# Upper half of the feed-forward's residual update on GpSimd instead of VectorE, in a two-layer transformer block kernel

## The chip, the cores and the metric

The kernel runs on all 8 cores of one Trainium2 chip. Each core computes one of the 8 sequences of the batch, from the same weights; no core talks to another. The time of a run is the device time of the slowest core, in microseconds (us). Lower is better.

## The reference, cut to what matters

Two layers are applied to `x`, which has 2048 tokens of width 1024 in each sequence. The mixer (a convolution group, a pooling group, a gated unit and an attention with compressed, selected and windowed keys) is only sketched here; the change is in the last line.

```python
for l in range(DEPTH):                                   # 2 layers
    h = rms_norm(x, pre_mix_norm[l])
    mix = concatenate([y_conv, y_pool, y_sgu, y_nsa])    # each from h @ w_in[l]
    x = x + rms_norm(mix @ w_out[l], post_mix_norm[l])
    h = rms_norm(x, pre_ffn_norm[l])
    f = square(relu(h @ ffn_w1[l]))                      # 1024 -> 4096
    x = x + rms_norm(f @ ffn_w2[l], post_ffn_norm[l])    # 4096 -> 1024
# rms_norm(y, g) = y * rsqrt(mean(y * y) + 1e-6) * g
```

In the compressed attention, `p_cmp = softmax(where(cmp_mask, s_cmp, NEG_INF))`: a query sees only blocks of keys that end before it.

## The kernel before

**Units.** The 2048 tokens are cut in 4 groups of 512, and a group of a layer is a unit: `NU` = 8 units, u = 0 to 7, `g = u % 4`. The mixer of unit u and the feed-forward of unit v = u - 1 are run side by side. A unit has four tiles of 128 tokens (`ti`).

**Order.** There is no scheduler at run time. Every engine has its own program, made of generators (`mixer`, `feed`, `finish`) that yield a due time ahead of each piece of work; `merged` takes the piece with the lowest due time next. An engine then works through its list strictly in that order, so a piece that waits for a semaphore holds everything behind it. Due times are in units: `mt(u, name, k)` is `u - 0.12` plus the place of a piece in the mixer's plan as a fraction of that plan's length, `ft(v, name, k)` the same for the feed-forward (from v + 1 to v + 2), and `xt(v, k)` is `v + 2.055 + 0.02 * k` for tile k's residual update of feed-forward v, so it falls in the early part of mixer unit u = v + 2 and feed-forward v + 1.

**Feed-forward of unit v.** For each of 32 slices n, TensorE multiplies by `ffn_w1` (L1104), ScalarE applies relu (L1361) and VectorE squares it into `fT` (L1870, `V.tensor_tensor(fT, r, r)`). Then come 64 pieces of `ffn_w2` (L1121). Weights stream through `NWS` = 7 slots `ws`, reloaded by DMAs from GpSimd's queue (L782, each a 512 KB piece after the cast to bf16) as soon as TensorE is done with a slot. ScalarE copies the lower 512 columns of the product to `yb`, the upper 512 to `y2` (which lies in the place of `fT[20:28]`), and sums the squares.

**End of unit v (v < 7).** VectorE makes a first guess of the reciprocal root (`nf`), GpSimd refines it (`newton`, 12 small operations on 128x4), and then VectorE does for each tile, at `xt(v, ti)`, two scalings and two additions to `xf`:

```python
V.scalar_tensor_tensor(hi, hi, rs, gpost[:, 1, 512:1024], ...)          # L1901, upper half
fstep(V.scalar_tensor_tensor(yb[:, ti, :], yb[:, ti, :], rs, ...))      # L1902, lower half
fafter()
V.tensor_tensor(xf[:, ti, 512:1024], hi, xf[:, ti, 512:1024], op=ALU.add)   # L1904
V.tensor_tensor(xf[:, ti, 0:512], yb[:, ti, :], xf[:, ti, 0:512], ...)      # L1905
```

Then SyncE's queue stores the tile (L627). Feed-forward v + 1 cannot put relu slices 8 to 11 in `yb` (L1361), nor slice 20 in `fT`, before these are done. Unit 7 has an own path, by ScalarE's root, at the very end.

**GpSimd's list (`pool_program`).** Besides the `ws` reloads it issues the mixer's weights (`wm`, L656 to L666) and half of the shifted copies for the convolution (L745), refines other norms, and masks the compressed attention: for each of four heads h, at `mt(u, "cq", h, 3)`, an `affine_select` on the 512 queries of `PT` (L764). ScalarE makes that tile by an exponential (L1252) from TensorE's scores (L919), and TensorE multiplies it with the values (L926) into sums that VectorE scales (L1673 to L1685). Ahead of this stand two short VectorE chains that TensorE waits for: `kcr` (L1647 to L1656, then L911) and `kcmpT` (L1659, then L919). After it comes the convolution (L943).

Of the kernel before, what the change touches and what calls it, by code (L numbers as in the profile page):

```python
# [16 lines left out]
NG = 4  # L17
# [241 lines left out]
    return v + 2.055 + 0.02 * k if v < NU - 1 else ft(v, "w2", 60 + k, 3)  # L259


def fp(v, name, k, share):

    return ft(v, name, k) + share * (ft(v, name, k, 1) - ft(v, name, k))


def build_program(tables):
# [14 lines left out]
    with ExitStack() as st:  # L282
# [197 lines left out]
        dve_nT = signal("dve_nT")  # L480
        dve_x = signal("dve_x")
        dve_f = signal("dve_f")
        dve_x2 = signal("dve_x2")

        pool_sguw = signal("pool_sguw")
        pool_pc = signal("pool_pc")
        pool_ln = signal("pool_ln")
        pool_step = signal("pool_step")

        def relu_out(v, n):  # L490

# [53 lines left out]
        def sync_program():  # L545
# [75 lines left out]
            def finish():  # L621
                for v in range(NU):
                    for i in range(4):
                        yield xt(v, i) + 1e-3
                        q.wait_ge(*dve_x2.at(v, i))
                        dst = x2_d if v < NG else out_d
                        dma(out=dst[rows(v, i), :], in_=xf[:, i, :]).then_inc(*x2_out[i].inc(v))  # L627
                    if v == NG - 1:
                        dma(out=gpost[:, 1, :], in_=P["post"][1, 1].partition_broadcast(128)).then_inc(*post_in[1].inc(1))
# [7 lines left out]
        def pool_program():  # L637
# [146 lines left out]
            def finish():  # L784
                for v in range(NU - 1):
                    yield ft(v, "w2", 63, 6)
                    q.wait_ge(*dve_bn.at(v, "f"))
                    newton(nf[:, 2], nf[:, 0], nf[:, 1], (v, "f"))

            merged(mixer(), feed(), finish())  # L790


# [335 lines left out]
        def act_program():  # L1128
# [221 lines left out]
            def feed():  # L1350
                for v in range(NU):
                    for n in range(32):
                        yield ft(v, "w1", n, 1)
                        q.wait_ge(*pe_w1.at(v, n))
                        if v and n < 8:
                            q.wait_ge(*(dve_f.at(v, n - 2) if n > 1 else pe_w2.at(v - 1, 63)))
                        elif n >= 4:
                            q.wait_ge(*dve_f.at(v, n - 4))
                            if v and n < 12:
                                q.wait_ge(*dve_x2.at(v - 1, n - 8))  # L1360
                        A.activation(out=relu_out(v, n), in_=ps[:, 4 + n % 4, :], func=AF.Relu).then_inc(*act_relu.inc(v, n))  # L1361
                    for dh in range(2):
                        for ti in range(4):
# [21 lines left out]
        def dve_program():  # L1385
# [471 lines left out]
            def feed():  # L1857
                for v in range(NU):
                    for n in range(32):
                        yield ft(v, "w1", n, 2)  # L1860
                        q.wait_ge(*act_relu.at(v, n))
                        if v:
                            q.wait_ge(*pe_w2.at(v - 1, 63))
                        else:
                            q.wait_ge(*pe_hn.at(0, "ffn", 3))
                            q.wait_ge(*pe_qk.at(1, 2))
                        if v and n == 20:
                            q.wait_ge(*dve_x2.at(v - 1, 3))
                        r = relu_out(v, n)
                        V.tensor_tensor(fT[:, n, :], r, r, op=ALU.mult).then_inc(*dve_f.inc(v, n))  # L1870

            def finish():
# [6 lines left out]
                for v in range(NU):  # L1879
                    last = v == NU - 1  # L1880
                    if not last:
                        yield ft(v, "w2", 63, 5)
                        q.wait_ge(*act_y.at(v, 1, 3))
                        if v:
                            q.wait_ge(*dve_x2.at(v - 1, 3))
                        step(V.scalar_tensor_tensor(nf[:, 2], ssf[:, :, 0], EPS, ssf[:, :, 1], op0=ALU.add, op1=ALU.add))
                        after()
                        guess(nf[:, 2], nf[:, 0]).then_inc(*dve_bn.inc(v, "f"))
                    for ti in range(4):
                        yield xt(v, ti)  # L1890
                        if last:
                            q.wait_ge(*act_sy.at(v, ti, 1))
                            fstep(V.reciprocal(rsf[:, ti:ti + 1], stf[:, ti:ti + 1]))
                            fafter()
                            rs, hi = rsf[:, ti:ti + 1], ps[:, 4 + ti, :]
                        else:
                            q.wait_ge(*pool_ln.at(v, "f"))
                            rs, hi = nf[:, 0, ti:ti + 1], y2[:, ti, :]
                        q.wait_ge(*post_in[1].at(v // NG))
                        q.wait_ge(*xf_in[ti].at(v))  # L1900
                        V.scalar_tensor_tensor(hi, hi, rs, gpost[:, 1, 512:1024], op0=ALU.mult, op1=ALU.mult)  # L1901
                        fstep(V.scalar_tensor_tensor(yb[:, ti, :], yb[:, ti, :], rs, gpost[:, 1, 0:512], op0=ALU.mult, op1=ALU.mult))  # L1902
                        fafter()
                        V.tensor_tensor(xf[:, ti, 512:1024], hi, xf[:, ti, 512:1024], op=ALU.add)  # L1904
                        V.tensor_tensor(xf[:, ti, 0:512], yb[:, ti, :], xf[:, ti, 0:512], op=ALU.add).then_inc(*dve_x2.inc(v, ti))  # L1905
# [79 lines left out]
```

## Time and profile before

| what | us |
|---|---|
| median of 3 timed runs | 1648.18 (1646.86 to 1649.28) |
| the profiled execution's own time | 1643.82 |
| its span, first to last instruction, slowest core (6) | 1642.7 |
| spans of all cores | 1637.3 to 1642.7 |
| TensorE (PE) busy on core 6 | 1542.3 (94% of the span) |
| VectorE (DVE) / ScalarE (ACT) / GpSimd (POOL) busy | 820.0 / 782.6 / 380.2 |

The profile is of one execution, on the slowest core. In it PE is TensorE's matmuls, DVE VectorE, ACT ScalarE, POOL GpSimd and SP SyncE. Times in a row of a timeline are: start, duration, engine, line, operation, tiles, count; in brackets stands the idle time of the engine ahead of it and what ended that.

### The profile page before, as it was taken

How to read it: one execution, taken by the hardware profiler on the slowest of the kernel's cores; microseconds unless marked ns; L12 is line 12 of the kernel's file. 1: busy time of each engine (PE TensorE's matmuls, PEld its weight loads, DVE VectorE, ACT ScalarE, POOL GpSimd, SP SyncE). 2: the span in 40 equal slices, each digit the busy share in tenths (PEclk: the TensorE clock that was granted, in tenths of full speed). 3: DMA queues.
4: the chain of work that ended last, by engine and by line, in shares of the span. 5: the costliest groups of instructions: out<-in, count | busy, mean ns of one | idle time of the engine just before them, and what ended most of it. 6: DMA issues, size and time to landing. Idle time of an engine off the chain costs nothing.

```text
span 1642.7 us, 33001 instructions; the slowest of 8 cores (1637.3 to 1642.7 us)
## 1 busy us (share of the span) xinstructions
PE 1542.3 (94%) x10934; PEld 787.6 (48%) x11120; DVE 820.0 (50%) x1719; ACT 782.6 (48%) x1609; POOL 380.2 (23%) x893
## 2 busy tenths in 40 slices
PE   6688999999999999999999999999999999999996
PEld 3454454545545455454454445554454545544442
DVE  5666742477324862236744486146742477213612
ACT  3355475345753367632455337534476344763311
POOL 3223211152112421014211422014210151001110
PEclk9779999999999999999999999999999999999998
DMA  9999878999959999599999999899996999657993
GB/s 200 164 178 205 144 153 174 175 182 188 208 111 179 188 192 217 107 169 187 210 187 179 165 203 197 168 184 187 195 196 121 172 192 215 100 99 143 199 179 97
DMA packets 89830, 283.70 MB, mean 173 GB/s; under 512 B 13856, under 2 KB 21024, under 8 KB 89408
## 3 DMA queue, kind: packets, MB, share of 16 engines
q0 software_dynamic: 58416, 191.72, 72.6%
q1 hardware_dynamic: 30192, 89.53, 16.5%
q8 instruction: 94, 1.54, 0.4%
q14 instruction: 72, 0.59, 0.1%
q10 hardware_dynamic: 1056, 0.31, 0.1%
HBM read 433.29 MB, written 33.55 MB: 284 GB/s over the span
## 4 chain that ended last, share of the span: by engine, by line
PE 81%; DVE 5%; DMA 5%; issue 4%; ACT 3%; POOL 1%; DVEq 0%; ACTq 0%; POOLq 0%; SPq 0%
PE ps L1104 24%; PE ps L1121 24%; PE ps L1062 6%; PE ps L852 5%; PE ps L832 4%; PE ps L996 4%; PE ps L1016 3%; DMA kwin<-sgu_b 3%; PE ps L994 2%; PE ps L943 2%; DMA wm<-w_feat 1%; PE ps L998 1%; PE ps L898 1%; PE ps L816 1%; DVE ps L1814 1%
## 5 line engine op out<-in xcount | busy, mean ns | idle before, releaser
L1121 PE MATMUL ps<-ws,fT 128*128 128x512 bf16 x1968 | 510.1, 381 | 9.9 <-DMA ws<-ffn_w 5.8
L1104 PE MATMUL ps<-hT,ws 128*128 128x512 bf16 x1971 | 499.8, 384 | 9.2 <-ACT fT L1361 3.4
L782 POOL DMA_DIRECT2D ws<-ffn_w x256 | 139.1, 544 | 901.6 <-PE ps L1121 500.7
L1282 ACT ACTIVATE PT<-ps 128x512 bf16<-128x512 f32 (+3 forms) x544 | 261.0, 494 | 122.1 <-PE ps L1016 97.9
L1104 PEld LDWEIGHTS ps<-hT,ws 128*128 128x128 bf16 x2048 | 177.5, 99 | 183.9 <-issue 22.4
L1121 PEld LDWEIGHTS ps<-ws,fT 128*128 128x128 bf16 x2048 | 180.0, 98 | 167.9 <-issue 12.1
L1870 DVE TENSOR_TENSOR fT<-yb 128x512 bf16<-128x512 f32 x200 | 137.4, 700 | 132.5 <-ACT yb L1361 131.7
L1361 ACT ACTIVATE yb<-ps 128x512 f32<-128x512 f32 x200 | 119.2, 597 | 169.6 <-PE ps L1104 161.5
L1016 PE MATMUL ps<-vaug,PT 128*128 128x65 bf16 x1648 | 139.1, 194 | 2.3 <-DVE RG L1783 2.1
L1016 PEld LDWEIGHTS ps<-vaug,PT 128*128 128x128 bf16 x1648 | 107.2, 98 | 63.0 <-issue 6.4
L852 PE MATMUL ps<-hT,wm 128*128 128x512 bf16 x491 | 115.9, 379 | 5.6 <-DVE qx L1627 1.9
L996 PE MATMUL ps<-qx,kslc 96*128 96x512 bf16 (+3 forms) x320 | 112.6, 352 | 1.0 <-ACT PT L1282 0.6
L832 PE MATMUL ps<-wm,hT 128*128 128x396 bf16 (+1 forms) x512 | 105.5, 337 | 3.9 <-ACT hT L1162 3.6
L1777 DVE RECIPROCAL hden<-ps 128x8 f32<-128x8 f32 x32 | 6.6, 205 | 184.1 <-PE ps L1016 183.9
L1361 ACT ACTIVATE fT<-ps 128x512 f32<-128x512 f32 x56 | 33.5, 598 | 100.0 <-PE ps L1104 84.0
L852 PEld LDWEIGHTS ps<-hT,wm 128*128 128x128 bf16 x504 | 48.6, 98 | 64.5 <-issue 7.2
L994 PE MATMUL ps<-qx,kwin 96*128 96x512 bf16 (+3 forms) x224 | 68.9, 309 | 7.0 <-ACT PT L1282 4.6
L832 PEld LDWEIGHTS ps<-wm,hT 128*128 128x128 bf16 x512 | 49.7, 99 | 50.1 <-issue 9.8
L1447 DVE RECIPROCAL rsm<-stm 128x1 f32<-128x1 f32 x68 | 11.1, 163 | 120.2 <-ACT stm L1134 120.0
L998 PE MATMUL ps<-tri,identb 128*128 128x128 bf16 x256 | 58.1, 227 | 0.0
L1305 ACT ACTIVATE hT<-ps 128x1024 bf16<-128x1024 f32 x28 | 28.6, 1020 | 58.2 <-PE ps L1062 58.2
L745 POOL DMA_DIRECT2D RG<-gT x112 | 55.2, 502 | 2.9 <-DVE gT L1620 1.7
(268 smaller groups left out, 1922.2 us busy)
## 6 DMA issues: line engine op xcount, KB each, us to landing
ws<-ffn_w POOLq DMA_DIRECT2D x256, 512.0 KB, 11.2
xm<-x SPq DMA_DIRECT2D x32, 512.0 KB, 12.9
x_d<-xm SPq DMA_DIRECT2D x32, 512.0 KB, 6.4
xf<-x_d SPq DMA_DIRECT2D x32, 512.0 KB, 22.9
xm<-x_d SPq DMA_DIRECT2D x32, 512.0 KB, 18.3
wm<-w_feat POOLq DMA_DIRECT2D x28, 512.0 KB, 11.1
wm<-w_out POOLq DMA_DIRECT2D x28, 512.0 KB, 14.9
x_d<-xf SPq DMA_DIRECT2D x16, 512.0 KB, 10.2
```

Of the source, the lines that this page charges most:

```text
L782: dma(out=ws[:, n % NWS, :], in_=src).then_inc(*ws_in[n % NWS].inc(v, k))
L832: t = T.matmul(ps[:, b0 + i, 0:wid], lhsT=hT[:, c, i * 128:(i + 1) * 128], rhs=w, start=(c == 0), stop=(c == 7))
L852: t = T.matmul(ps[:, b0 + n % 4, :], lhsT=w, rhs=hT[:, c, :], start=(c == 0), stop=(c == 7))
L994: t = T.matmul(ps[:, n % 2, 0:ncol], lhsT=kwin[0:96, kt * 128:(kt + 1) * 128], rhs=qx[0:96, h, c0:c0 + ncol], start=True, stop=not (diag o ...
L996: t = T.matmul(ps[:, n % 2, 0:ncol], lhsT=kslc[0:96, kt * 128:(kt + 1) * 128], rhs=qx[0:96, h, c0:c0 + ncol], start=True, stop=not (diag o ...
L1016: t = T.matmul(ps[:, 2 + h % 2, c0:c0 + 65], lhsT=PT[:, N % NPT, (qt - qlo) * 128:(qt - qlo + 1) * 128], rhs=vaug[:, kt, br, :], start=(fi ...
L1062: t = T.matmul(ps[:, bank, :], lhsT=src[:, cc, i * 128:(i + 1) * 128], rhs=w, start=(c == 0), stop=(c == 7))
L1104: t = T.matmul(ps[:, 4 + n % 4, :], lhsT=w, rhs=hT2[:, c, :], start=(c == 0), stop=(c == 7))
L1121: t = T.matmul(ps[:, 4 + ti, :], lhsT=fT[:, s8 * 4 + c, ti * 128:(ti + 1) * 128], rhs=ws[:, slot, c * 512:(c + 1) * 512], start=(s8 == 0 a ...
L1282: A.activation(out=PT[:, N % NPT, 0:ncol], in_=ps[:, n % 2, 0:ncol], func=AF.Exp, scale=SCALE).then_inc(*act_p.inc(N))
L1361: A.activation(out=relu_out(v, n), in_=ps[:, 4 + n % 4, :], func=AF.Relu).then_inc(*act_relu.inc(v, n))
L1870: V.tensor_tensor(fT[:, n, :], r, r, op=ALU.mult).then_inc(*dve_f.inc(v, n))
```

## The change

For units v < 7, VectorE keeps the scaling and addition of the lower 512 columns of each tile, at the same due times `xt`. The upper 512 columns go to GpSimd: three operations for each tile (scale by the row's factor, multiply by the gain, add to `xf`), each waiting for the one before it. They have due times of their own, `xh(v, ti) = v + 2.1 + 0.035 * ti`, so they stand spread out in GpSimd's list. SyncE stores the tile after both halves, at `xh` instead of `xt`. Waits that stood on the old signal are put on the lower half (`dve_xlo`) or the upper half (`pool_xhi`), as each needs.

```diff
+def xh(v, k):
+
+    return v + 2.1 + 0.035 * k
...
             def finish():
                 for v in range(NU):
                     for i in range(4):
-                        yield xt(v, i) + 1e-3
-                        q.wait_ge(*dve_x2.at(v, i))
+                        yield (xt if v == NU - 1 else xh)(v, i) + 1e-3
+                        if v == NU - 1:
+                            q.wait_ge(*dve_x2.at(v, i))
+                        else:
+                            q.wait_ge(*dve_xlo.at(v, i))
+                            q.wait_ge(*pool_xhi.at(v, i))
...
                     newton(nf[:, 2], nf[:, 0], nf[:, 1], (v, "f"))
+                    for ti in range(4):
+                        yield xh(v, ti)
+                        y, x = y2[:, ti, :], xf[:, ti, 512:1024]
+                        q.wait_ge(*pool_ln.at(v, "f"))
+                        q.wait_ge(*post_in[1].at(v // NG))
+                        q.wait_ge(*xf_in[ti].at(v))
+                        G_.tensor_scalar(y, y, nf[:, 0, ti:ti + 1], None, op0=ALU.mult).then_inc(*pool_step.inc())
+                        q.wait_ge(*pool_step.last())
+                        G_.tensor_tensor(y, y, gpost[:, 1, 512:1024], op=ALU.mult).then_inc(*pool_step.inc())
+                        q.wait_ge(*pool_step.last())
+                        G_.tensor_tensor(x, y, x, op=ALU.add).then_inc(*pool_xhi.inc(v, ti))
...
                             if v and n < 12:
-                                q.wait_ge(*dve_x2.at(v - 1, n - 8))
+                                q.wait_ge(*dve_xlo.at(v - 1, n - 8))
...
                         if v and n == 20:
-                            q.wait_ge(*dve_x2.at(v - 1, 3))
+                            q.wait_ge(*pool_xhi.at(v - 1, 3))
...
                         if v:
-                            q.wait_ge(*dve_x2.at(v - 1, 3))
+                            q.wait_ge(*pool_xhi.at(v - 1, 3))
...
                     for ti in range(4):
                         yield xt(v, ti)
-                        if last:
-                            q.wait_ge(*act_sy.at(v, ti, 1))
-                            fstep(V.reciprocal(rsf[:, ti:ti + 1], stf[:, ti:ti + 1]))
-                            fafter()
-                            rs, hi = rsf[:, ti:ti + 1], ps[:, 4 + ti, :]
-                        else:
-                            q.wait_ge(*pool_ln.at(v, "f"))
-                            rs, hi = nf[:, 0, ti:ti + 1], y2[:, ti, :]
                         q.wait_ge(*post_in[1].at(v // NG))
                         q.wait_ge(*xf_in[ti].at(v))
+                        if not last:
+                            q.wait_ge(*pool_ln.at(v, "f"))
+                            fstep(V.scalar_tensor_tensor(yb[:, ti, :], yb[:, ti, :], nf[:, 0, ti:ti + 1], gpost[:, 1, 0:512], op0=ALU.mult, op1=ALU.mult))
+                            fafter()
+                            V.tensor_tensor(xf[:, ti, 0:512], yb[:, ti, :], xf[:, ti, 0:512], op=ALU.add).then_inc(*dve_xlo.inc(v, ti))
+                            continue
+                        q.wait_ge(*act_sy.at(v, ti, 1))
+                        fstep(V.reciprocal(rsf[:, ti:ti + 1], stf[:, ti:ti + 1]))
+                        fafter()
+                        rs, hi = rsf[:, ti:ti + 1], ps[:, 4 + ti, :]
```

## Rows read from the trace of the kernel before

**Rows 1.** The page: span, and busy time of each engine.

```profile
span 1642.7 us, 33001 instructions; the slowest of 8 cores (1637.3 to 1642.7 us)
...
PE 1542.3 (94%) x10934; PEld 787.6 (48%) x11120; DVE 820.0 (50%) x1719; ACT 782.6 (48%) x1609; POOL 380.2 (23%) x893
```

**Rows 2.** Waits of PE: for whom, us in total, times, longest.

```profile
PE ps L1121 <- DMA ws<-ffn_w: 5.8, 4, 2.2
PE ps L919 <- DVE kcmpT L1659: 4.8, 3, 2.4
...
PE ps L926 <- POOL PT L764: 4.4, 9, 2.0
PE ps L911 <- DVE kcr L1656: 4.3, 4, 1.7
...
PE ps L1104 <- ACT fT L1361: 3.4, 4, 1.5
...
PE ps L943 <- DVE oacc L1685: 2.6, 3, 1.4
```

**Rows 3.** Groups of DVE by form: busy us, mean ns, idle before.

```profile
L1901 DVE SCALAR_TENSOR_TENSOR fT<-fT,nf,gpost 128x512 f32<-128x512 f32 x28 | 20.9, 746 | 6.4 <-POOL nf L703 6.3
...
L1904 DVE TENSOR_TENSOR xf<-fT,xf 128x512 f32<-128x512 f32 x28 | 19.4, 692 | 2.9
```

**Rows 4.** Timeline of DVE in mixer unit 2.

```profile
344.61 1.51 DVE L1526 SCALAR_TENSOR_TENSOR mixedT<-tmpA,invp 64x512 bf16<-64x512 f32 x2
...
357.71 0.69 DVE L1870 TENSOR_TENSOR fT<-fT 128x512 bf16<-128x512 f32 x1 [0.89 <-ACT fT L1361]
358.32 0.74 DVE L1901 SCALAR_TENSOR_TENSOR fT<-fT,nf,gpost 128x512 f32<-128x512 f32 x1
...
359.83 0.69 DVE L1904 TENSOR_TENSOR xf<-fT,xf 128x512 f32<-128x512 f32 x1
...
361.15 0.22 DVE L1647 CAST vcmp<-ps 32x64 bf16<-32x64 f32 x1
...
366.49 1.93 DVE L1526 SCALAR_TENSOR_TENSOR mixedT<-tmpA,invp 64x512 bf16<-64x512 f32 x2
```

**Rows 5.** Groups of POOL by form, columns as in rows 3.

```profile
L764 POOL TENSOR_SCALAR_AFFINE_SELECT PT<-PT 128x512 bf16<-128x512 bf16 x8 | 7.7, 988 | 11.6 <-ACT PT L1252 11.6
...
L699 POOL TENSOR_TENSOR nf<-nf 128x4 f32<-128x4 f32 x21 | 4.2, 200 | 3.0
...
L689 POOL TENSOR_SCALAR_AFFINE_SELECT sguwT<-sguwT 128x512 bf16<-128x512 bf16 x2 | 1.3, 646 | 9.0 <-DMA kwin<-sgu_b 9.0
```

**Rows 6.** Timeline of POOL in mixer unit 2.

```profile
359.37 0.53 POOL L782 DMA_DIRECT2D ws<-ffn_w  x1 [2.64 <-PE ps L1104]
365.88 4.02 POOL L764 TENSOR_SCALAR_AFFINE_SELECT PT<-PT 96x512 bf16<-96x512 bf16 x4 [5.98 <-ACT PT L1252]
```

**Rows 7.** Timeline of POOL in mixer units 4 and 5: the four masks.

```profile
786.99 3.21 POOL L764 TENSOR_SCALAR_AFFINE_SELECT PT<-PT 32x512 bf16<-32x512 bf16 x4 [3.79 <-ACT PT L1252]
...
962.61 4.18 POOL L764 TENSOR_SCALAR_AFFINE_SELECT PT<-PT 64x512 bf16<-64x512 bf16 x4 [3.80 <-ACT PT L1252]
```

**Rows 8.** Timeline of PE in mixer units 4 and 5: products with the values.

```profile
789.72 0.29 PE L926 MATMUL ps<-vcmp,PT 32*128 32x65 bf16 x4
...
965.93 0.33 PE L926 MATMUL ps<-vcmp,PT 64*128 64x97 bf16 x4
966.94 0.33 PE L926 MATMUL ps<-vcmp,PT 64*128 64x97 bf16 x4 [0.69 <-POOL PT L764]
```

**Rows 9.** Timeline of POOL at the start of the last feed-forward.

```profile
1518.72 1.14 POOL L782 DMA_DIRECT2D ws<-ffn_w  x2 [0.29 <-issue]
1521.72 0.53 POOL L782 DMA_DIRECT2D ws<-ffn_w  x1 [1.87 <-PE ps L1104]
```

**Rows 10.** Stretches of that time: busy us by engine, granted clock, DMA share, GB/s.

```profile
1520.00:1525.00 5.00, 4.68 (x21) 1.83 (x20) 4.79 (x9) 0.60 (x1) 0.53 (x1) 1.00 0.75 112
1525.00:1530.00 5.00, 2.39 (x11) 1.00 (x12) 4.90 (x9) 1.79 (x3) 0.53 (x1) 1.00 1.05 229
```

More of the change, by code:

```diff
@@ L482, in build_program @@
         dve_f = signal("dve_f")
+        dve_xlo = signal("dve_xlo")
         dve_x2 = signal("dve_x2")
@@ L488, in build_program @@
         pool_step = signal("pool_step")
+        pool_xhi = signal("pool_xhi")
         def relu_out(v, n):
```

## The prediction

> **What bounds the kernel now.** I read the page first: TensorE is busy for 94% of the span, VectorE for half of it, GpSimd for 23% [rows 1]. So VectorE time as such is not worth anything; only what TensorE waits for is. The waits of PE come next [rows 2]. Those that VectorE could shorten are `kcr` (4.3 us, four times), `kcmpT` (4.8 us, three times), `oacc` (2.6 us, three times) and, through ScalarE's relu, 3.4 us at the start of the last feed-forward. That is 15 us, 0.9% of the run, and a ceiling. The same view has two waits on which the change leans from the other side: 4.4 us for GpSimd's masks (nine times, so hardly any slack there), and 5.8 us for `ws` loads.
>
> Then the timelines, in the stretch of the units u = v + 2 in which tiles of unit v are updated. In unit 2 VectorE goes without a pause from the pooling into the four tiles, the last at 358.32, and only then comes to the `kcr` chain at 361.15, for which TensorE waits [rows 4]. GpSimd has gaps of 2.6 and 6 us in the same stretch [rows 6], and in units 4 and 5 one of 3.8 us ahead of the masks [rows 7]. The order of the lists I worked out from the due times.
>
> **What is removed.** For each of 28 tiles VectorE loses a scaling of 0.746 us and an addition of 0.692 us [rows 3]: 1.44 us, less some 0.15 us because the lower addition now follows right behind the scaling that it waits for. Call it 1.3 us a tile, 36 us of VectorE in all. How much reaches TensorE? In unit 2 the square at 357.71 waited for ScalarE, that is for TensorE's own pace [rows 4]; what tiles 0 to 2 save ahead of it becomes idle time, and only the last tile's 1.3 us moves `kcr`. I allow 1.3 us in each of the five units with such a wait: 6.4 us of the 9.1, before GpSimd takes its share.
>
> **What is added, and its price.** Three GpSimd operations on 128x512 f32, each behind the other. The trace has none. Its nearest rows are the mask of 128x512 with one input, 0.646 us where little else ran, and the 128x4 product, 0.200 us [rows 5]. So 0.446 us for 508 columns and one input. One input gives 0.65 us; two inputs that are read one after the other give 0.2 + 2 x 0.446 = 1.09 us. With two pauses of 0.15 us (rows 5: 3.0 us idle over 21) a block of three takes 0.65 + 1.09 + 1.09 + 0.3 = 3.1 us. Bounds: 2.25 us if the second input is free, 5.3 us if each operand costs what a mask costs in company (1.0 us).
>
> The GPSIMD Engine Reference of the Trainium skill (3.1, and 4.1 on choosing an engine) advises against additions on this engine: 4497 ns for two f32 inputs of 2048 columns, about twice VectorE. No row here shows that; a quarter of it is an estimate of 1.12 us, and by it the block is 3.2 us instead of 3.1 us and the sum below grows by 0.1 us.
>
> **The two engines get in each other's way.** Four masks in a row take 4.02 and 4.18 us while VectorE runs [rows 6, 7], 1.0 us each, against 0.646 us [rows 5]. VectorE's L1526, with both inputs in SBUF, takes 1.93 us a pair there against 1.51 us earlier in the unit [rows 4]. I price this at 0.4 us for each GpSimd operation that meets such a VectorE operation. A block in full company is 3.1 + 3 x 0.4 = 4.3 us. The other way round VectorE loses up to the reading time of the GpSimd operations, 0.45 + 0.9 + 0.9 us a tile, which is more than the 1.3 us that it is relieved of: nearly all of VectorE's work in this stretch has two SBUF inputs.
>
> SBUF — State Buffer of the Trainium skill ("Who interferes with whom") says that the later of two such operations blocks until the earlier one is through. By that rule each of the three would wait up to 0.69 us and the block be 5.2 us; the rows agree with the blocking but show 0.4 us, which I use. By the rule the sum would be some 2 us larger, 0.9 us for each of two blocks.
>
> **Where the blocks stand in GpSimd's list.** The masks of unit u are due at u - 0.12 + (45.79 + 0.3 h) / length, where the length of the mixer's plan is 141.09 in unit 4 and 160.29 in unit 5. That gives 4.2048, 4.2070, 4.2091, 4.2112 and 5.1660, 5.1678, 5.1697, 5.1716. The blocks are due at u + 0.100, 0.135, 0.170, 0.205. So in unit 4 the last block, 4.205, falls between masks 0 and 1, and in unit 5 the third, 5.170, between masks 2 and 3.
>
> - Unit 5. Mask 3 ended at 962.61 + 4.18 = 966.8 and TensorE was already waiting 0.69 us for it; ahead of it, from 965.93, it has nothing else in its list [rows 7, 8]. The whole block goes onto TensorE's path. VectorE is idle for part of it, so I take 3.5 us.
> - Unit 4. Mask 1 ended at 786.99 + 2 x 0.80 = 788.6, and its product started at 789.72 [rows 7, 8]: slack 1.1 us. The block costs 3.5 - 1.1 = 2.4 us, and as masks 2 and 3 are moved by as much, about 2.5 us.
> - Units 2, 3, 6, 7. The first two blocks stand ahead of the masks. In unit 2 block 0 can start 2.6 us ahead of the reload at 359.37, and mask 0 is ready at 365.88 [rows 6]: 356.7 + 4 + 0.5 + 4 = 365.2. It just fits; nothing is charged at 3 to 4.3 us a block. With 5.3 us it would end 2 us late.
> - Blocks behind the masks fall where VectorE scales the compressed sums for which the convolution waits (`oacc`). A small product of that chain has two SBUF inputs and can be held for one GpSimd operation, up to 1.1 us. I take 0.5 us in four units, +2 us (0 to 4).
>
> The `ws` reloads that stand behind a block go out up to 4.3 us later. In the mixer units seven slots cover that: TensorE waited for `ws` only 5.8 us in all [rows 2], in the last feed-forward, where no mixer stretches the pace. There the four blocks come between reloads that are due every two slices, with no mixer in between. At 1520 to 1525 the DMA engines have a share of 0.75 and from 1525 on 1.05 [rows 10]: from there the loads set the pace, and TensorE's 3.4 us behind ScalarE are not on the path. A reload at 1521.72 [rows 9] that goes out 2 us later leaves the DMA idle when it could work. I take +1.5 us (0 to 3).
>
> The 28 stores of `xf` move back in SyncE's list with their blocks. Behind a waiting store stand the next loads of `xm` and, far later, of `xf`; neither is named in the waits of PE, and I cost this at nothing. The new waits on `pool_xhi` for slice 20 and for the next guess stand a third of a unit and a unit behind the last block: nothing.
>
> **The sum.** Blocks among masks 3.5 + 2.5 = +6.0. VectorE's relief: 6.4 us at most, of which GpSimd's operations take back more than half, -2.5. Convolution +2.0, last unit +1.5. In all +7.0 us on 1643.82 us, the profiled execution's own time: 1650.8. The median of the timed runs is 4.4 us above that execution, so I predict 1655 us.
>
> **Rivals.**
> - *No change.* The two engines meet rarely. Then the relief is 6.4 us, the convolution and the last unit cost nothing, and the blocks cost 3.1 + 2.0 = 5.1 us: -1.3 us, 1647. Against it stand the masks' 1.0 us. For it, the blocks are spread and VectorE will have more pauses.
> - *Faster.* The second input is free: a block of 2.25 us costs 2.25 + 1.15 = 3.4 us among the masks, and 6.4 us of relief and 1 us at the convolution come back: -4 us, 1644. This decides from blocks below some 2.4 us. Nothing but the lower bound speaks for it.
> - *Much slower.* Blocks of 5 us and more: 5.3 + 4.2 among the masks, masks late in the other four units by 2, 1, 2 and 1 us, convolution 4 and last unit 3, no relief: +22 us, 1671. GpSimd on this width with two inputs is unseen here, so it stays possible.
>
> **How the numbers follow.** The forecast has 0.55, much slower 0.13, no change 0.20, faster 0.12. A difference under 0.2% (3.3 us) can't be told from none. So slower 0.68, same 0.20, faster 0.12. The range takes the forecast with its bounds, the no-change case, the slow half of the faster one and the near side of the much slower one: 1645 to 1667.
>
> **What would show it.** In the changed profile: in unit 5 three GpSimd operations between masks 2 and 3, and TensorE waiting some 3.5 us for L764; in unit 4 the same behind mask 0, 2.5 us; the total of that wait from 4.4 to about 10 us. Waits for `kcr` and `kcmpT` from 9.1 to 6 or 7 us. GpSimd busier by 28 x 3 to 4 us, VectorE's squares longer where they meet it. I am wrong if a block takes under 2.4 us, if `kcr` and `kcmpT` vanish altogether, or if the masks among the blocks are no longer what TensorE waits for.

## The result, and the profile after

The changed kernel takes 1677.84 us (median of 4 runs, 1674.89 to 1679.18), the kernel before 1648.73 us (4 runs, 1646.86 to 1649.41). The ratio is 1.0176, 95% interval 1.0164 to 1.0189: slower by 29 us. Forecast were 1655 us and a range of 1645 to 1667, so the sign was right and the size wrong by a factor of four. In some executions a few cores show a lower granted clock and take longer; the ratios leave such executions out, except in experiment 10, where only the profiled execution was free of this.

The profiled execution of the changed kernel took 1679.02 us. Its page, the lines that answer to [rows 1]:

```profile
span 1677.9 us, 33336 instructions; the slowest of 8 cores (1672.3 to 1677.9 us)
...
PE 1569.4 (94%) x11120; PEld 792.6 (47%) x11120; DVE 832.8 (50%) x1663; ACT 782.3 (47%) x1609; POOL 506.2 (30%) x977
```

VectorE has 56 instructions less and is still busier: 832.8 us against 820.0 us. The two operations of 28 tiles that it gave up come to 40 us [rows 3], so what it kept takes some 53 us longer. This is the first sign that the relief was eaten up on VectorE itself. The waits of PE, which answer to [rows 2] (L948 was L926, L965 was L943, L933 was L911, L941 was L919, L1143 was L1121):

```profile
PE ps L948 <- POOL PT L775: 13.9, 13, 5.5
PE ps L965 <- DVE oacc L1707: 10.8, 4, 2.9
PE ps L1143 <- DMA ws<-ffn_w: 7.1, 6, 2.5
PE ps L933 <- DVE kcr L1678: 5.9, 3, 2.6
...
PE ps L941 <- DVE kcmpT L1681: 4.6, 3, 2.1
...
PE ps L1126 <- ACT fT L1383: 3.3, 3, 1.6
```

The masks went from 4.4 to 13.9 us and `oacc` from 2.6 to 10.8 us. `kcr`, which was to be relieved, went from 4.3 to 5.9 us, and `kcmpT` stayed. The new groups on GpSimd (busy us, mean ns, idle before; [rows 5] has no such operation):

```profile
L806 POOL TENSOR_SCALAR fT<-fT,nf 128x512 f32<-128x512 f32 x28 | 48.4, 1729 | 0.9
L810 POOL TENSOR_TENSOR xf<-fT,xf 128x512 f32<-128x512 f32 x28 | 40.3, 1441 | 4.0
L808 POOL TENSOR_TENSOR fT<-fT,gpost 128x512 f32<-128x512 f32 x28 | 36.5, 1305 | 4.2
```

With two pauses of 0.15 us a block takes 1.73 + 1.31 + 1.44 + 0.3 = 4.8 us. Now the two engines side by side in mixer unit 2, GpSimd first, then VectorE (start us, us, idle before in brackets; compare [rows 4, 6]):

```profile
364.64 1.27 POOL L808 TENSOR_TENSOR fT<-fT,gpost 128x512 f32<-128x512 f32 x1
366.05 1.53 POOL L810 TENSOR_TENSOR xf<-fT,xf 128x512 f32<-128x512 f32 x1
...
381.15 1.26 POOL L808 TENSOR_TENSOR fT<-fT,gpost 128x512 f32<-128x512 f32 x1
```

```profile
364.70 1.75 DVE L1917 SCALAR_TENSOR_TENSOR yb<-yb,nf,gpost 128x512 f32<-128x512 f32 x1
366.56 1.57 DVE L1919 TENSOR_TENSOR xf<-yb,xf 128x512 f32<-128x512 f32 x1
...
381.21 1.23 DVE L1699 TENSOR_TENSOR cden<-gsig,cden 128x16 f32<-128x16 f32 x1
```

VectorE's scaling (0.75 us when alone) begins 0.06 us after GpSimd's product and ends at 366.45, 0.54 us after that product's end at 365.91: it did its work afterwards. GpSimd's addition began at 366.05, ran into the scaling, and took 0.26 us more than the 1.27 us of an undisturbed product. VectorE's addition (0.69 us) then ended 0.55 us after GpSimd's, at 368.13. The two engines let each other through by turns, an instruction at a time. The product of 128x16 (0.18 us in units 4 and 5) took 1.23 us and ended with GpSimd's product, at 382.4; behind it stands `oacc`.

This is no single case. On the slowest core 40 of VectorE's operations with two inputs in SBUF began under a product or an addition of GpSimd. All 40 ended behind it, and 34 of them took over 0.25 us longer than usual. Of the 19 that had one of their two inputs in PSUM (the tile `ps`) instead, none grew by more than 0.02 us, though they ran under the same operations.

In unit 5 one block stands between masks 2 and 3, as forecast. GpSimd, then PE:

```profile
980.14 3.27 POOL L775 TENSOR_SCALAR_AFFINE_SELECT PT<-PT 64x512 bf16<-64x512 bf16 x3 [2.10 <-ACT PT L1274]
983.41 2.50 POOL L806 TENSOR_SCALAR fT<-fT,nf 128x512 f32<-128x512 f32 x1
986.06 1.26 POOL L808 TENSOR_TENSOR fT<-fT,gpost 128x512 f32<-128x512 f32 x1
987.46 1.26 POOL L810 TENSOR_TENSOR xf<-fT,xf 128x512 f32<-128x512 f32 x1
988.67 0.61 POOL L775 TENSOR_SCALAR_AFFINE_SELECT PT<-PT 64x512 bf16<-64x512 bf16 x1
```

```profile
989.43 0.48 PE L948 MATMUL ps<-vcmp,PT 64*128 64x97 bf16 x4 [5.54 <-POOL PT L775]
```

Last, two of the waits' ends and the stretches around them (us, PE busy with its instructions, granted clock, DMA share, GB/s):

```profile
369.59 0.17 PE L933 MATMUL ps<-identb,kcr 32*64 32x32 bf16 x1 [2.65 <-DVE kcr L1678]
```

```profile
369.90:373.30 3.40, 3.40 (x8) 0.50 1.05 182
...
987.70:994.50 6.80, 5.07 (x15) 0.50 0.96 205
994.50:998.00 3.50, 3.50 (x73) 1.00 1.04 224
```

TensorE waited 2.65 us for `kcr` up to 369.59 and 5.54 us for the mask up to 989.43, and around the end of each wait the granted clock was 0.50, 1.2 GHz instead of 2.4, for 3.4 and 6.8 us. In the profile's clock records, from 300 us on, such stretches sum up to 29.4 us before and 58.0 us after in the mean of the eight cores (36.6 and 60.4 us on the slowest core of each). In that mean PE's idle time from 300 us on grew from 41.1 to 59.6 us. So of the 34.7 us between the mean spans of the two profiled executions, 18.5 us are idle time, and the 28.6 us more at half clock account for at most 14.3 us, since half a stretch is the most that half speed can lose.

### The profile page after: what moved, and what is told of

It is laid out like the page before. It is cut to its first block, busy times and chain, and to the rows that moved or that the text cites. A ratio compares the mean times of both kernels' runs of the same rounds, so it can differ in the third digit from the quotient of the medians.

```text
span 1677.9 us, 33336 instructions; the slowest of 8 cores (1672.3 to 1677.9 us)
## 1 busy us (share of the span) xinstructions
PE 1569.4 (94%) x11120; PEld 792.6 (47%) x11120; DVE 832.8 (50%) x1663; ACT 782.3 (47%) x1609; POOL 506.2 (30%) x977
## 4 chain that ended last, share of the span: by engine, by line
PE 77%; DVE 7%; DMA 6%; issue 5%; ACT 3%; POOL 2%; DVEq 0%; ACTq 0%; POOLq 0%; SPq 0%
PE ps L1143 24%; PE ps L1126 21%; PE ps L1084 6%; PE ps L874 5%; PE ps L854 4%; PE ps L1018 4%; PE ps L1038 3%; DMA kwin<-sgu_b 3%; DMA ws<-ffn_w 2%; PE ps L1016 2%; PE ps L965 2%; DVE fT L1892 1%; PE ps L1020 1%; DMA wm<-w_feat 1%; PE ps L838 1%
## 5 line engine op out<-in xcount | busy, mean ns | idle before, releaser
L1143 PE MATMUL ps<-ws,fT 128*128 128x512 bf16 x2048 | 524.8, 381 | 7.1 <-DMA ws<-ffn_w 7.1
L1126 PE MATMUL ps<-hT,ws 128*128 128x512 bf16 x2048 | 521.0, 388 | 3.4 <-ACT fT L1383 3.3
L1143 PEld LDWEIGHTS ps<-ws,fT 128*128 128x128 bf16 x2048 | 179.9, 98 | 170.5 <-issue 15.3
L1892 DVE TENSOR_TENSOR fT<-yb 128x512 bf16<-128x512 f32 x200 | 142.3, 726 | 128.8 <-ACT yb L1383 127.9
L1469 DVE RECIPROCAL rsm<-stm 128x1 f32<-128x1 f32 x68 | 11.1, 163 | 122.5 <-ACT stm L1156 122.4
L1892 DVE TENSOR_TENSOR fT<-fT 128x512 bf16<-128x512 f32 x56 | 48.1, 869 | 31.7 <-ACT fT L1383 31.2
## 6 DMA issues: line engine op xcount, KB each, us to landing
ws<-ffn_w POOLq DMA_DIRECT2D x256, 512.0 KB, 10.8
x_d<-xf SPq DMA_DIRECT2D x16, 512.0 KB, 14.3
```

Of the source, the lines that this page charges most:

```text
L1126: t = T.matmul(ps[:, 4 + n % 4, :], lhsT=w, rhs=hT2[:, c, :], start=(c == 0), stop=(c == 7))
L1143: t = T.matmul(ps[:, 4 + ti, :], lhsT=fT[:, s8 * 4 + c, ti * 128:(ti + 1) * 128], rhs=ws[:, slot, c * 512:(c + 1) * 512], start=(s8 == 0 a ...
```

## The experiments

**Theory** at the outset: the blocks cost by what they do to the two lists, masks late behind a block and VectorE's chains late because GpSimd shuts VectorE out. **Rivals:** the place of the work in the unit, whichever engine does it; the mere length of a block in GpSimd's list; TensorE's clock after a wait. Ratios are those to the kernel before, run on the same chip, with 95% intervals; a part in a thousand is 1.65 us.

**1. The relief by itself.** The upper half is left out in units 0 to 6, on both engines (so it is neither scaled nor added).

```diff
-                        G_.tensor_scalar(y, y, nf[:, 0, ti:ti + 1], None, op0=ALU.mult).then_inc(*pool_step.inc())
...
-                        G_.tensor_tensor(x, y, x, op=ALU.add).then_inc(*pool_xhi.inc(v, ti))
```

> The upper half's scaling and addition is left out altogether for units 0 to 6 (neither VectorE nor GpSimd does it, so the upper half of x is not updated there); SyncE stores at the old due times. This is the relief of VectorE alone, with nothing added on GpSimd. Theory A (the loss of the change lies in GpSimd's blocks): at or a little below the kernel before, 1637 to 1646 us; the waits for kcr and kcmpT, 9.1 us before, fall to under 4 us, and so does the time at half clock after them. Rival B (the shift itself, for instance the new waits between the lower scaling and addition and the later order, costs): it stays above 1660 us.

Measured 1634.07 us, ratio 0.9938 (0.9925 to 0.9950): 10.2 us faster than before, and below the range of theory A. Waits of PE:

```profile
PE ps L936 <- POOL PT L774: 4.8, 14, 0.7
PE ps L929 <- DVE kcmpT L1669: 3.3, 3, 2.0
PE ps L953 <- DVE oacc L1695: 3.3, 4, 1.1
...
PE ps L921 <- DVE kcr L1666: 0.8, 2, 0.4
```

The wait for `kcr` is all but gone; `kcr` and `kcmpT` together are 4.1 us. So VectorE's two operations were worth 10.2 us, and GpSimd's blocks cost 39 us against that.

**2. No block among the masks.** The two blocks that fell between masks in units 4 and 5 are due behind the last mask.

```diff
+    if (v, k) in ((2, 3), (3, 2)):
+        return mt(v + 2, "cq", 3, 4)
```

> The change, but block 3 of mixer unit 4 and block 2 of mixer unit 5 are due right behind the last mask instead of among the masks; nothing else is moved. Theory A: TensorE's two waits of 3.8 and 5.5 us for the masks go, and with them the 3.4 and 6.8 us at half clock behind them (1.7 and 3.4 us of work lost): 9 to 14 us less than the change, about 1665 us. Rival B (GpSimd's work slows VectorE wherever it stands): under 5 us less.

Measured 1668.51 us, 1.0148 (1.0134 to 1.0162): some 5 us come back of the 9.3 us that PE waited at these two places, as rival B expected (under 5 us) and not theory A (9 to 14 us). The masks are back at 4.6 us, but

```profile
PE ps L967 <- DVE oacc L1709: 17.2, 6, 5.0
```

`oacc` had 10.8 us in the change, and `kcr` and `kcmpT` grew too, from 10.5 to 15.1 us together. The delay was moved on more than it was removed.

**3. The clock.** Matmuls whose result nobody uses fill six of the long waits (9 to 24 each), so that TensorE does not stand still.

```diff
+            def fill(bank, n):
+                for _ in range(n):
+                    T.matmul(ps[:, bank, :], lhsT=identb[:], rhs=hT2[:, 0, :], start=True, stop=True)
...
+                fill(0, {2: 11, 6: 11}.get(u, 0))
```

> The change, with extra products of 128x512 on TensorE, into a bank that is overwritten afterwards, in the six places where it waits over 2 us for kcr (units 2, 6: 11 each), kcmpT (units 3, 7: 9 each) and the masks (unit 4: 16, unit 5: 24), so that it does not stand idle there; the waits themselves stay. Theory A (behind such a wait TensorE runs at half clock, and that is a large part of the loss): the stretches at half clock behind these six places, 27 us in all, go, which gives back up to 13.6 us: 1664 to 1669 us. Rival C (only the length of the waits counts): 1676 to 1680 us, no change or a little slower.

Measured 1668.57 us, 1.0150 (1.0136 to 1.0164). Stretches at half clock sum up to 31.5 us instead of 58.0 us in the mean of the cores, which could give 13 us at the most. By the ratio some 4 us came, and the intervals just touch. By the time itself it is 9.3 us, within theory A's range, but the kernel before ran some 4 us faster in this comparison too. The filling can hardly have cost much of its own: it took 18.3 us in place of six waits that come to 18.8 us in the change. So taking that half clock away gave back 4 to 9 us of the 13 us that it could, and what the rest of it costs stays open.

**4. The blocks later.** For the tiles of unit v, blocks due 0.26 to 0.40 of a unit into unit v + 2 instead of 0.10 to 0.21, the waits of the next normalization split by tile, and unit 6 on VectorE as before.

```diff
-    return v + 2.1 + 0.035 * k
+    return v + 2.26 + 0.045 * k
```

> The blocks of units 0 to 5 are due at v + 2.26 + 0.045 ti, behind the masks and the compressed sums, with the wait of slices 20, 22, 24 and 26 split by tile; unit 6, whose blocks fall in the last feed-forward, is left to VectorE as before. Theory A: none of the blocks is in front of anything that TensorE waits for, and VectorE's relief is kept: 1638 to 1646 us, at or below the kernel before. Rival B (contention with VectorE costs wherever the blocks stand): 1660 us or more.

Measured 1661.76 us, 1.0109 (1.0095 to 1.0123). `kcr` and `oacc` are back at 2.6 and 3.6 us and the masks at 4.7 us, but a wait stands where the change has none of that size:

```profile
PE ps L982 <- DVE tmpA L1736: 9.0, 4, 2.8
```

Another chain of VectorE is held up there, and 1661.76 us is what rival B expected. Neither of the places tried, here and in experiment 2, made GpSimd's blocks free.

**5. Writes instead of operations.** Six writes of zero to the slice take the place of the three operations (the upper half is neither scaled nor added).

```diff
-                        G_.tensor_scalar(y, y, nf[:, 0, ti:ti + 1], None, op0=ALU.mult).then_inc(*pool_step.inc())
...
+                        for _ in range(5):
+                            G_.memset(y, 0.0).then_inc(*pool_step.inc())
...
+                        G_.memset(y, 0.0).then_inc(*pool_xhi.inc(v, ti))
```

> The change with the three operations of each block replaced by six fills of the same 128x512 place on GpSimd, at the same due times and in the same chain of waits: a block of about the same length that writes to SBUF and reads nothing (the upper half of x is not updated for units 0 to 6). Theory A (a GpSimd operation that reads SBUF and a VectorE operation with two inputs in SBUF hold each other up, and this makes most of the loss): VectorE is as free as with the relief alone, the waits for oacc and kcr fall below 4 us each, the masks stay late; 1642 to 1654 us. Rival Q (the blocks cost by their places in GpSimd's list, whatever they do): 1668 us or more.

Measured 1643.36 us, 0.9997 (0.9987 to 1.0006): as before, 9.7 us above experiment 1, and as theory A expected, down to the waits. The masks are as late as in the change, and `oacc` has only 3.4 us:

```profile
PE ps L947 <- POOL PT L775: 13.0, 14, 3.7
```

A write takes 0.53 us and a block 3.8 us, so length and kind are both changed here; experiments 6 to 8 part them. VectorE's chain to `kcr` in unit 2 is undisturbed:

```profile
360.02 0.69 DVE L1891 TENSOR_TENSOR fT<-fT 128x512 bf16<-128x512 f32 x1 [1.03 <-ACT fT L1382]
360.63 0.75 DVE L1916 SCALAR_TENSOR_TENSOR yb<-yb,nf,gpost 128x512 f32<-128x512 f32 x1
361.48 0.69 DVE L1918 TENSOR_TENSOR xf<-yb,xf 128x512 f32<-128x512 f32 x1
...
362.96 0.17 DVE L1677 TENSOR_TENSOR kcr<-ctmp 32x16 bf16<-32x16 f32 x1
```

**6. Longer writes.** As 5, but eight writes: a block of 5.0 us, the change's own length.

```diff
-                        for _ in range(5):
+                        for _ in range(7):
```

> The same 24 early places and the four at the end, but each block is eight GpSimd writes of zero into the 128x512 slice of fT in place of the three operations (the upper half is neither scaled nor added): eight at 0.52 to 0.53 us with 0.1 us between them make a block of about 4.9 us, the length of the change's own block, without one read of SBUF. Theory (VectorE is held by GpSimd's two-input operations; length and place matter only where a mask stands behind a block): like the six writes plus at most the masks of units 4 and 5, 1.2 us of block each, ratio 0.999 to 1.004, waits on oacc and kcr together under 6 us. Rival (the length of the blocks in GpSimd's list is what costs): ratio 1.010 to 1.018, as the change.

Measured 1656.39 us, 1.0070 (1.0057 to 1.0083), above the range that the theory gave and below that of the rival.

```profile
PE ps L947 <- POOL PT L775: 22.8, 16, 5.2
...
PE ps L932 <- DVE kcr L1677: 1.7, 3, 0.9
```

Length alone costs mainly through one wait, the masks, which are now late in all six units; `kcr` and `oacc` stay under 2 us together. It gives 21.7 us above experiment 1, where the change has 39 us: length is a cause, but not the only one.

**7. One input from SBUF.** Each block is three scalings by the row factor (product and addition left out).

```diff
-                        G_.tensor_tensor(y, y, gpost[:, 1, 512:1024], op=ALU.mult).then_inc(*pool_step.inc())
+                        G_.tensor_scalar(y, y, nf[:, 0, ti:ti + 1], None, op0=ALU.mult).then_inc(*pool_step.inc())
```

> The same places; each block is three scalings of the slice by its row factor (the product with the weight and the addition are left out), 1.57 to 1.73 us each as in the change, so a block of about 5 us that reads SBUF with one input. Theory (only operations with two inputs from SBUF shut VectorE out: in the trace of the change VectorE's two-input operations that began under the scaling grew by 0.15 us in the mean, those under the product and the addition by 1.0): ratio 1.000 to 1.006, the waits on oacc and kcr back near those of the eight writes. Rival one (any GpSimd operation that reads SBUF holds VectorE): 1.013 to 1.022. Rival two (the length alone): the same as the eight writes, whatever those give.

Measured 1669.75 us (two executions, 1669.67 and 1669.83 us), 1.0151 (1.0131 to 1.0170). By the number this is what rival one expected, and the theory missed it. The trace shows a mixture. The scalings took 1.73, 1.75 and 1.75 us, a block 5.5 us and more, and the largest wait is that of the masks again:

```profile
PE ps L948 <- POOL PT L775: 25.2, 15, 5.4
```

But that is only 2.4 us more than in experiment 6, and the kernel is 13 us slower than that one. `ws` waits add 3.1 us, and `kcr`, `kcmpT` and `oacc` together 4.4 us (10.0 against 5.6 us), so VectorE's chains are late too, if less than in the change (21.3 us). The rest lies in stretches at half clock, which are 10.7 us longer in the mean of the cores, at most 5.3 us of work. GpSimd and VectorE in the same stretch:

```profile
361.66 1.57 POOL L808 TENSOR_SCALAR fT<-fT,nf 128x512 f32<-128x512 f32 x1 [0.17 <-POOL fT L806]
363.40 1.73 POOL L810 TENSOR_SCALAR fT<-fT,nf 128x512 f32<-128x512 f32 x1 [0.17 <-POOL fT L808]
```

```profile
361.71 1.19 DVE L1917 SCALAR_TENSOR_TENSOR yb<-yb,nf,gpost 128x512 f32<-128x512 f32 x1
363.00 0.69 DVE L1919 TENSOR_TENSOR xf<-yb,xf 128x512 f32<-128x512 f32 x1
```

VectorE's scaling grew by 0.44 us and was through at 362.90, before GpSimd's ended at 363.23; its addition did not grow at all. Of the 127 operations with two inputs in SBUF that began under a scaling, 29 grew by over 0.25 us, by 0.50 us at most. So a scaling by a row factor disturbs VectorE far less than a product does, but not nothing, and it takes long itself. How the 13 us divide between the two isn't shown.

**8. Two inputs from SBUF.** GpSimd makes only the product and the addition (the scaling is left out): a block of 2.9 us, shorter than that of experiment 5.

```diff
-                        G_.tensor_scalar(y, y, nf[:, 0, ti:ti + 1], None, op0=ALU.mult).then_inc(*pool_step.inc())
-                        q.wait_ge(*pool_step.last())
```

> The same places; GpSimd leaves the scaling by the row factor out and makes only the product with the weight and the addition (1.27 to 1.44 us each): a block of 2.8 us, shorter than the six writes (3.76 us first start to last end, ratio 0.9997) and far shorter than the eight (5.04 us, 1.007). Theory (two causes: the length of a block, which makes the masks late, and the hold of its two-input operations on VectorE, which makes kcr, kcmpT and oacc late): the first is gone, the second stays as far as two operations of a block make it, ratio 1.003 to 1.012, with waits on oacc, kcr and kcmpT above 15 us together and on the masks under 8. Rival (the length alone decides): at most what the six writes give, 0.995 to 0.999, with few such waits.

Measured 1677.47 us, 1.0180 (1.0166 to 1.0194): all of the change's loss, and more than the theory's range allowed. The same stretch as in experiment 5, GpSimd, then VectorE:

```profile
365.04 1.28 POOL L806 TENSOR_TENSOR fT<-fT,gpost 128x512 f32<-128x512 f32 x1
366.46 1.54 POOL L808 TENSOR_TENSOR xf<-fT,xf 128x512 f32<-128x512 f32 x1
```

```profile
362.76 1.75 DVE L1890 TENSOR_TENSOR fT<-fT 128x512 bf16<-128x512 f32 x1
364.44 2.45 DVE L1915 SCALAR_TENSOR_TENSOR yb<-yb,nf,gpost 128x512 f32<-128x512 f32 x1
366.99 1.56 DVE L1917 TENSOR_TENSOR xf<-yb,xf 128x512 f32<-128x512 f32 x1
...
369.34 0.17 DVE L1676 TENSOR_TENSOR kcr<-ctmp 32x16 bf16<-32x16 f32 x1
```

From the square's start to that of `kcr`'s last product it takes 6.6 us here and 2.9 us in experiment 5. The scaling at 364.44 had begun 0.60 us ahead of GpSimd's product, by the recorded starts, and still ended 0.57 us behind it. That happened to 13 of the 20 such operations of VectorE that began ahead of a product or addition, by less than their own usual time, here, and to none of 17 in the change, where a scaling comes first in each block. It can be a reason why two operations lose as much as the change's three. Waits of PE:

```profile
PE ps L931 <- DVE kcr L1676: 13.7, 5, 4.3
PE ps L963 <- DVE oacc L1705: 10.7, 3, 5.4
PE ps L939 <- DVE kcmpT L1679: 7.0, 3, 2.6
PE ps L946 <- POOL PT L775: 6.4, 6, 3.0
```

The three of VectorE sum up to 31 us, and the masks are hardly late. With 3.8 us of writes the ratio is 0.9997, with 2.9 us of two-input operations 1.0180. That rules out length alone as the cause, and place in GpSimd's list alone too, since both stand at the same places.

**9. The addition alone on GpSimd**, one operation of 1.33 us for each slice; VectorE scales as before.

```diff
-                        G_.tensor_scalar(y, y, nf[:, 0, ti:ti + 1], None, op0=ALU.mult).then_inc(*pool_step.inc())
...
+                            V.scalar_tensor_tensor(y2[:, ti, :], y2[:, ti, :], nf[:, 0, ti:ti + 1], gpost[:, 1, 512:1024], op0=ALU.mult, op1=ALU.mult)
```

> GpSimd makes only the last of the three operations, the addition to x (1.27 us); VectorE scales the upper half in one operation as before the change. Theory A: VectorE is relieved of 0.69 us a tile and held for 1.27 us at most, and the masks are late by 1.3 us instead of 4.5: about a quarter to a third of the loss, 1648 to 1658 us. Rival Q: only the two places among the masks count, 1645 to 1650 us.

Measured 1658.39 us (two executions, 1659.80 and 1656.98 us), 1.0083 (1.0064 to 1.0102), just above theory A's range. The masks cost 3.0 us, `kcr`, `kcmpT` and `oacc` together 28.6 us. A single short operation a slice is enough for half of the loss.

**10. Three two-input operations.** The scaling is written as a product with the row factor repeated over the columns.

```diff
+                        G_.tensor_tensor(y, y, nf[:, 0, ti:ti + 1].to_broadcast([128, 512]), op=ALU.mult).then_inc(*pool_step.inc())
```

> The change with the scaling by the row's factor made as a product with that factor broadcast along the row, instead of an operation with a scalar from SBUF, which took 1.57 us alone. If such a product costs the 1.27 us of the others, a block is 0.3 us shorter: 2 to 6 us less than the change. If a broadcast input is read as slowly as the scalar, nothing.

```profile
L806 POOL TENSOR_TENSOR fT<-fT,nf 128x512 f32<-128x512 f32 x28 | 30.1, 1074 | 0.4
```

The operation is shorter by 0.66 us in the mean, and yet the kernel is not the 2 to 6 us faster that were expected. The five executions together give 1701.78 us, 1.0348 (1.0332 to 1.0365); the profiled one alone took 1685.92 us, 1.0250 times the kernel before, which is above the change as well. `kcr` has 11.3 us there, `oacc` 14.1 us. Here the first operation of a block has two inputs too.

**11. The same place on VectorE.** The upper half goes back to VectorE, in two operations, but at the due times of the change's blocks.

```diff
+                        yield xh(v, ti)
...
+                        V.scalar_tensor_tensor(y, y, nf[:, 0, ti:ti + 1], gpost[:, 1, 512:1024], op0=ALU.mult, op1=ALU.mult).then_inc(*dve_ustep.inc())
...
+                        V.tensor_tensor(x, y, x, op=ALU.add).then_inc(*dve_xhi.inc(v, ti))
```

> The upper half on VectorE again, two operations of 0.75 and 0.69 us for each slice, but due where the change has GpSimd's blocks (0.1 to 0.21 of a unit after the unit's end) and with the change's single wait on the fourth slice at tile 20 of the next normalization. Theory (the engine and its hold on the port cost, not the place): each slice puts 1.44 us in front of what is due after it on VectorE, against at least 4.5 us of GpSimd block, ratio 0.997 to 1.003. Rival (the place among the convolution's and the compressed keys' steps is bad by itself, for whichever engine): 1.007 or more, with waits on oacc, kcr and kcmpT above 15 us together.

Measured 1652.58 us, 1.0048 (1.0036 to 1.0061): between theory and rival in time, and like the rival in its waits. `oacc` has 11.1 us, `kcmpT` 6.9 us, `kcr` 6.8 us. So these due times are bad in VectorE's list as well, by some 8 us over before; the change, at the same due times, is 21 us slower still.

**12. Later on VectorE.** As 11, but due 0.31 to 0.385 of a unit into unit v + 2, and the next normalization waits for each slice by itself.

```diff
-    return v + 2.1 + 0.035 * k
+    return v + 2.31 + 0.025 * k
...
-                        if v and n == 20:
-                            q.wait_ge(*pool_xhi.at(v - 1, 3))
+                        if v and n in (20, 22, 24, 26):
+                            q.wait_ge(*dve_xhi.at(v - 1, (n - 20) // 2))
```

> No work on GpSimd: VectorE does the upper half itself, in the same two operations as before the change, but for its own due times v + 2.31 + 0.025 ti, behind the crowded stretch; stores wait for both halves. Theory A: the crowded stretch is relieved as with the upper half left out, and the work costs little where it now stands; 1634 to 1642 us, below the kernel before. Rival: the work costs wherever it stands, 1645 us or more.

Measured 1641.71 us, 0.9979 (0.9970 to 0.9988): faster than both kernels, with the whole of the work done. `kcr` has 2.7 us and the masks 4.8 us. It lies in the range of theory A. About a third of experiment 1's gain can be had by moving the work in time, with the split wait, without moving it to another engine.

How much VectorE was held up shows in one count over the records of each trace, between 320 and 1500 us: by how much instructions exceed the lower quartile of their own line and shape, summed where it is over 0.25 us.

| kernel | GpSimd's block | VectorE lengthened by | ratio |
|---|---|---|---|
| before | none | 6.6 us | 1 |
| 1, upper half left out | none | 7.0 us | 0.9938 |
| 5, six writes | 3.8 us | 8.3 us | 0.9997 |
| 6, eight writes | 5.0 us | 6.1 us | 1.0070 |
| 7, three scalings | 5.5 us and more | 18.6 us | 1.0151 |
| 9, addition alone | 1.3 us | 33.1 us | 1.0083 |
| the change | 4.8 us | 43.3 us | 1.0176 |
| 8, product and addition | 2.9 us | 48.3 us | 1.0180 |
| 10, three products | 4.3 us | 55.3 us | 1.0250 |

Among the kernels that take both operations off VectorE (all but the kernel before and 9), two quantities, the length of the block and the lengthening, order the ratios where neither does alone. The places are the same in all of them; in experiment 4, at later places, 49.5 us of lengthening gave only 1.0109. The two don't add up: 21.7 us for length (experiment 6 against 1) and 39.9 us for the hold with short blocks (8 against 1) are more than the change's 39 us. Where VectorE's chains come late TensorE comes late to the masks too and may find them ready; the masks' 22.8 us in experiment 6 against 13.9 us in the change fit that, but it wasn't tested by itself.

## Why the prediction was wrong

- **The relief** was mis-sized: 6.4 us at most, net 2.5 us. By itself it is worth 10.2 us (8.2 to 12.4, experiment 1).
- **The block's price** was mis-sized, 3.1 us alone and 4.3 us in company. It is 1.57 + 1.27 + 1.27 + 0.3 = 4.4 us alone and 4.8 us in the mean. The products were near (1.09 us forecast). The scaling, taken from the mask at 0.65 us, took 1.57 us, more than an operation with two inputs. That one input is cheaper had been read from a mask, a different operation.
- **The blocks among masks** were right in place, too low in price: 5.5 us for 3.5 in unit 5, 3.8 us for 2.5 in unit 4. "It just fits" held in the other units of the change, where TensorE came late itself; with an undisturbed VectorE and much the same length the masks were late in all six (experiment 6).
- **The convolution**, +2 us, was mis-sized. The mechanism was named, a small product held for one GpSimd operation, and the trace shows it (1.23 us for 0.18 at 381.21), but it was charged once for a chain, and only there. `oacc` rose by 8.2 us.
- **The hold on VectorE is the step that failed.** It was seen: "nearly all of VectorE's work in this stretch has two SBUF inputs", and VectorE was to lose up to 2.25 us a tile where it is relieved of 1.3 us. From this followed a loss on `kcr` and `kcmpT`. But the sum used it only to take back "more than half" of the relief and kept -2.5 us as a gain. Measured were 10.5 us of waits after 9.1 us before, where 6 to 7 us were forecast, and experiment 1 shows 4.1 us without GpSimd. With `oacc`, VectorE's chains cost 9.6 us more than before where the sum had -0.5 us. Experiment 5, without the hold, gives 0.9997 and experiment 8, with it and a shorter block, 1.0180; the length of the blocks comes second, with 1.0070 at the change's length (experiment 6).

The SBUF — State Buffer page of the Trainium skill ("Who interferes with whom") says that an operation of VectorE with two SBUF inputs contends with one of GpSimd that reads SBUF and not with one that only writes it, and that the later one blocks wholly. The runs agree on writes (8.3 and 6.1 us of lengthening against 6.6 us before) and on products (1.75 us for 0.75 at 364.70). On who is the later one experiment 8 differs: by the recorded starts 13 operations of VectorE that had begun ahead of a product were held as well. The prediction set this rule aside for the 0.4 us of a mask, which it took for the price of every meeting. For scalings the rule goes too far: at 363.00 in experiment 7 an addition of VectorE ran its usual 0.69 us under two of them. In both points the measurement decides.

- **The clock** had no term. Half-clock stretches grew by 28.6 us in the mean of the cores, at most 14.3 us of work; experiment 3 took 26.5 us of them away and gained some 4 us by its ratio.
- **The last unit**, loads and stores. `ws` rose from 5.8 to 7.1 us, near the +1.5 us. Stores and the waits on `pool_xhi` show in no wait of PE, as forecast.
- **Of the rivals**, "much slower", 1671 us with a chance of 0.13, came nearest, with blocks near its 5 us, but by way of masks late everywhere; the change got there through `oacc` and `kcr`.

Open is how much of the at most 14.3 us the clock really cost, how the loss divides between the hold and the length of the blocks, and why experiment 10 lost as much as it did.

## What to carry to other kernels

Before an elementwise step is handed to another engine, ask what kind of operation it becomes there: here two-input operations on GpSimd stopped VectorE's operations with two inputs in SBUF for their own length, down to a product of 16 columns, and the price is paid by whatever chain TensorE waits for next. Write-only operations at the same places, and then operations with two inputs, are a quick test of whether length or contention costs. Where the engine relieved has idle time later in the unit, moving the work in time on the same engine (here 0.9979) can beat moving it away (1.0176).

## What the runs showed of the hardware

- A scaling by a row factor of 128x512 f32 on GpSimd takes 1.57 us, the product of two such arrays 1.27 us, the product with a factor repeated over the columns 1.07 us in the mean, a write of zeros 0.53 us.
- A product or addition of GpSimd made VectorE's operations with two inputs in SBUF wait for its end, whatever their size: 40 of 40 that began under one in the change, 30 of 30 in experiment 8. With one of the two inputs in PSUM none grew by more than 0.02 us (19 in each of the two). A scaling on GpSimd cost them 0.50 us at most.
- Operations with one input weren't all spared: under GpSimd's products and additions in the change a copy of 128x16 took 1.18 us instead of 0.18 us (at 370.55) and a scaling of 128x128 by VectorE 1.24 us instead of 0.23 us (at 387.67).
- Writes lengthened none of the 77 two-input operations that began under one in experiment 5, but a copy of 128x16 took 0.54 us beside them (at 363.97) instead of 0.16 us.
- After waits of 2.65 and 5.54 us TensorE's granted clock stood at 0.50 for 3.4 and 6.8 us.
